# The last seven query blocks of each expert layer are loaded during the mixer, into buffers that the expert rows use later

### What is the reference?

```python
def first_block(...):                 # second_block: another mixer, the same experts
    x = x + mixer(rmsnorm(x, norm_mix_g)) @ w_out
    x = x + peer(rmsnorm(x, norm_ffn_g), peer_wq, peer_subkeys, peer_u, peer_v)
    return rmsnorm(x, final_norm_g)

def block(xb):                        # 128 tokens of peer
    q = (xb @ wq).reshape(t, PEER_HEADS, 2, PEER_DQ // 2)        # wq: 1024 x 2048
    s = jnp.einsum('thpd,hpkd->thpk', q, subkeys)
    s_top, i_top = lax.top_k(s, K)                               # K = 16
    cand = (s_top[:, :, 0, :, None] + s_top[:, :, 1, None, :]).reshape(t, PEER_HEADS, K * K)
    c_top, c_idx = lax.top_k(cand, K)
    e = i1 * N_KEYS + i2                                         # from i_top, c_idx
    g = jax.nn.softmax(c_top, axis=-1)
    ue, ve = jnp.take(u, e, axis=0), jnp.take(v, e, axis=0)
    act = jax.nn.gelu(jnp.einsum('thkd,td->thk', ue, xb), approximate=False)
    return jnp.einsum('thk,thkd->td', g * act, ve)
```

### Which lines change?

The last seven blocks of `wq` (and of `wq2`) no longer pass through the ring. They go to seven fixed places of 1024 columns: one at column 31744 of the arena, two in each of `lands[7]`, `lands[8]` and `lands[9]`. SyncE issues them just ahead of the first block of `w_out` (`w_out2`), after waits on TensorE work that shows those places to be free. Splitting reads them there. In exchange the gathers have seven landing buffers at first; buffer 7 joins at gather 48, buffer 8 at 64, buffer 9 at 80, each after the blocks in it are split. A table fixed at build time (`land_of`, `land_used`) says where gather k lands and which earlier step it waits for. The scratch output of the squares moves to column 24576.

```diff
@@ -291,17 +291,45 @@
 
         behind_wa = [pieces_of[k + 1][0] for k, e in enumerate(plan) if e[0] == "wa" and plan[k + 1][0] != "wa"]
 
+
+        held_at = [region(31744, 1024), *(z[:, s:s + 1024] for z in lands[7:] for s in (0, 1024))]
+        held = {}
+        for name in ("wq", "wq2"):
+            ks = [k for k, e in enumerate(plan) if e[0] == name]
+            for n, k in enumerate(ks[-len(held_at):]):
+                held[k] = n
+        ringed = [k for k in range(len(plan)) if k not in held]
+        ring_no = {k: n for n, k in enumerate(ringed)}
+
+
+        land_of, land_used, free = [], [], [*range(7)]
+        last_use = {}
+        for k in range(NT * 8 * K):
+            if k in (48, 64, 80):
+                free.insert(0, 7 + (k - 48) // 16)
+            z = free.pop(0)
+            land_of.append(z)
+            land_used.append(last_use.get(z))
+            last_use[z] = k
+            free.append(z)
+
         def landed(k):
-            return sems[f"w_slot{k % SLOTS}"], 16 * (k // SLOTS + 1)
+            if k in held:
+                return sems[f"w_held{held[k]}"], 16 if plan[k][0] == "wq" else 32
+            return sems[f"w_slot{ring_no[k] % SLOTS}"], 16 * (ring_no[k] // SLOTS + 1)
 
         for n in range(SLOTS):
             sems[f"w_slot{n}"] = ctx.enter_context(nc.semaphore(f"w_slot{n}"))
+        for n in range(len(held_at)):
+            sems[f"w_held{n}"] = ctx.enter_context(nc.semaphore(f"w_held{n}"))
 
         bank_taken = [ctx.enter_context(nc.semaphore(f"bank_taken{b}")) for b in range(8)]
 
         def raw(p):
             k, half = pieces[p]
-            s = (k % SLOTS) * 1024 + half * 512
+            if k in held:
+                return held_at[held[k]][:, half * 512:(half + 1) * 512]
+            s = (ring_no[k] % SLOTS) * 1024 + half * 512
             return ring[:, s:s + 512]
 
         def split(p):
@@ -309,7 +337,8 @@
             return parts[:, s:s + 512], parts[:, s + 512:s + 1024]
 
         def ring_of(k):
-            return ring[:, (k % SLOTS) * 1024:(k % SLOTS + 1) * 1024]
+            s = (ring_no[k] % SLOTS) * 1024
+            return ring[:, s:s + 1024]
 
 
 
@@ -604,7 +633,7 @@
                         ys = [bank(("y", e, t, hf), (6, 2)[t] + hf) for hf in range(2)]
                     pq.wait_ge(*on(("diag", e, k)))
                     for hf in range(2):
-                        ins = pe.matmul(ys[hf][:, :], diags[:, k % 4, :], lands[k % LANDS][:, D + hf * 512:D + (hf + 1) * 512],
+                        ins = pe.matmul(ys[hf][:, :], diags[:, k % 4, :], lands[land_of[k]][:, D + hf * 512:D + (hf + 1) * 512],
                                         start=k % (8 * K) == 0, stop=k % (8 * K) == 8 * K - 1)
                         if hf == 0 and k % (8 * K) == 8 * K - 1:
                             ins.then_inc(*up("pe_y", ("y", e, t)))
@@ -928,7 +957,8 @@
             def squares(tag, i, ready):
                 aq.wait_ge(*on(ready))
                 for t in range(NT):
-                    ac.activation(junk[:, t, i * T:(i + 1) * T], xA[:, t, i * T:(i + 1) * T], ACT.Square,
+                    z = junk if tag == "mix" else region(24576, 2048, t=2)
+                    ac.activation(z[:, t, i * T:(i + 1) * T], xA[:, t, i * T:(i + 1) * T], ACT.Square,
                                   accum_out=part_sums[:, t, i:i + 1]).then_inc(*up("a_squares", (tag, "squares", i, t)))
 
             def features_hi(tag, gain, free, c2s=range(4)):
@@ -1657,7 +1687,7 @@
 
                 def dot(k):
                     t = tile_of(k)
-                    z = lands[k % LANDS][:, 0:D]
+                    z = lands[land_of[k]][:, 0:D]
                     vq.wait_ge(*on(("xg", e, t)))
                     vq.wait_ge(*on(("rows", e, k)))
                     ve.scalar_tensor_tensor(z, z, 1.0, xg[t], ALU.mult, ALU.mult,
@@ -2154,7 +2184,7 @@
             gp.dma_start(wab[:, :], d["wab"]).then_inc(*up("dma_wab", "ld_wab", 16))
             ahead(18 * 4 - PARTS + 4)
 
-            def experts(e, out_features, sk, normed_rows, final_rows, rows_uv):
+            def experts(e, wq, out_features, sk, normed_rows, final_rows, rows_uv):
                 gq.wait_ge(*on(("full", (out_features, 3))))
                 gp.dma_start(keys.rearrange("p (b c) n -> p b (c n)", b=2), sk.rearrange("b p n -> p b n")).then_inc(
                     *up("dma_keys", ("keys", e), 16))
@@ -2164,13 +2194,17 @@
                 ahead(8 * 4 - PARTS - 8)
                 for k in range(NT * 8 * K):
                     gq.wait_ge(*on(("eidx", e, k // K)))
-                    if k >= LANDS:
-                        gq.wait_ge(*on(("weighed", e, k - LANDS)))
-                    gp.indirect_dma_start(lands[k % LANDS], None, rows_uv,
+                    if land_used[k] is not None:
+                        gq.wait_ge(*on(("weighed", e, land_used[k])))
+                    for h, n in held.items():
+                        if land_used[k] is None and land_of[k] >= 7 and (plan[h][0], (n + 1) // 2) == (wq, land_of[k] - 6):
+                            for p in pieces_of[h]:
+                                gq.wait_ge(*on(("lo", p)))
+                    gp.indirect_dma_start(lands[land_of[k]], None, rows_uv,
                                           bass.IndirectOffsetOnAxis(ap=eidx[:, k:k + 1], axis=0)).then_inc(
-                        *up(f"dma_rows{k % LANDS}", ("rows", e, k), 16))
-
-            experts(1, "w_out", d["sk"], d["ffn1"], d["fin1"], d["uv"])
+                        *up(f"dma_rows{land_of[k]}", ("rows", e, k), 16))
+
+            experts(1, "wq", "w_out", d["sk"], d["ffn1"], d["fin1"], d["uv"])
 
 
 
@@ -2199,7 +2233,7 @@
             for _ in range(len(fillers) - EARLY - 1):
                 item()
             ahead(8 * 4 - PARTS + 4)
-            experts(2, "w_out2", d["sk2"], d["ffn2"], d["fin2"], d["uv2"])
+            experts(2, "wq2", "w_out2", d["sk2"], d["ffn2"], d["fin2"], d["uv2"])
 
 
 
@@ -2210,14 +2244,23 @@
                 sp.dma_start(xA[:, :, i * T:(i + 1) * T], d["x"][:, :, i * T:(i + 1) * T]).then_inc(
                     *up(f"dma_x{i}", ("ld_x", i), 16))
             for k, (name, i, whole) in enumerate(plan):
-                if k >= SLOTS:
-                    if plan[k - SLOTS][2]:
-                        sq.wait_ge(*on(("whole", k - SLOTS)))
-                    for p in pieces_of[k - SLOTS]:
+                if k in held:
+                    continue
+                if k in (plan.index(("w_out", 0, False)), plan.index(("w_out2", 0, False))):
+                    for h in range(4):
+                        sq.wait_ge(*on(("full", ("aT", 1, h)) if name == "w_out" else ("full", ("OB", h // 2, h % 2))))
+                    for h, n in held.items():
+                        if plan[h][0] == ("wq" if name == "w_out" else "wq2"):
+                            sp.dma_start(held_at[n], d[plan[h][0]][plan[h][1]]).then_inc(*up(f"w_held{n}", None, 16))
+                if ring_no[k] >= SLOTS:
+                    before = ringed[ring_no[k] - SLOTS]
+                    if plan[before][2]:
+                        sq.wait_ge(*on(("whole", before)))
+                    for p in pieces_of[before]:
                         sq.wait_ge(*on(("lo", p)))
                 if (name, i) == ("w_in2", 0):
                     sq.wait_ge(*on(("rows", 1, NT * 8 * K - 1)))
-                sp.dma_start(ring_of(k), d[name][i]).then_inc(*up(f"w_slot{k % SLOTS}", None, 16))
+                sp.dma_start(ring_of(k), d[name][i]).then_inc(*up(f"w_slot{ring_no[k] % SLOTS}", None, 16))
             for t in range(NT):
                 for hf in range(2):
                     s = slice(hf * 512, (hf + 1) * 512)
```

### What does the profiler show before the change?

One profiled execution on the slowest core, in us unless ns is written; L12 is line 12 of the kernel. 1 busy time (PEld: TensorE's weight loads), 2 busy tenths in 40 slices (PEclk: granted clock), 3 DMA queues, 4 the chain that ended last, 5 costly groups with the idle time before them and its releaser, 6 DMA issues.

```text
span 1995.5 us, 22608 instructions
## 1 busy us (share of the span) xinstructions
PE 1698.5 (85%) x7622; PEld 1043.3 (52%) x7622; DVE 1301.0 (65%) x2852; ACT 929.8 (47%) x2422; POOL 827.6 (41%) x756
## 2 busy tenths in 40 slices
PE   7987998878887877799899999978998777877777
PEld 7985444422332222499899999964444222222222
DVE  4677766766776665557846774467766767676644
ACT  5554545444544443465525444455445444444443
POOL 3334333333333333267615474653333333333331
PEclk9999999999999999999999999999999999999999
DMA  7447999999999999654303333579999999999996
GB/s 245 138 160 281 421 421 421 421 422 421 422 421 422 421 421 422 252 159 140 104 22 107 106 106 124 183 267 421 421 421 421 422 421 422 422 421 421 422 421 277
DMA packets 102053, 637.61 MB, mean 320 GB/s; under 512 B 11264, under 2 KB 12544, under 8 KB 36144
## 3 DMA queue, kind: packets, MB, share of 16 engines
q0 software_dynamic: 75216, 543.73, 65.7%
q1 hardware_dynamic: 26720, 92.43, 14.3%
HBM read 635.07 MB, written 1.05 MB: 319 GB/s over the span
## 4 chain that ended last, share of the span: by engine, by line
PE 40%; DMA 34%; DVE 13%; ACT 9%; issue 3%; POOL 1%; SPq 0%; DVEq 0%; ACTq 0%; POOLq 0%
DMA arena<-in_uv,arena 29%; PE pb L607 18%; DMA spare<-in_uv,arena 5%; PE pb L360 5%; PE pb L362 5%; PE pb L361 5%; ACT arena L1055 3%; DVE arena L1663 3%; PE pb L433 1%; PE pb L743 1%; PE pb L734 1%; DVE parts L1315 1%; ACT arena L1050 1%; ACT L1047 1%; ACT L1043 1%
## 5 line engine op out<-in xcount | busy, mean ns | idle before, releaser
L607 PE MATMUL pb<-arena 128*128 128x512 f32 x1848 | 914.3, 626 | 217.3 <-ACT arena L1055 216.4
L1663 DVE SCALAR_TENSOR_TENSOR arena<-arena,pb 128x1024 f32<-128x1024 f32 x462 | 563.2, 1220 | 361.6 <-DMA arena<-in_uv,arena 361.4
L2169 POOL DMA_INDIRECT arena<-in_uv,arena x462 | 437.0, 946 | 723.7 <-PE pb L607 680.7
L607 PEld LDWEIGHTS pb<-arena 128*128 128x128 f32 x1848 | 324.6, 193 | 770.6 <-ACT arena L1055 508.2
L2147 POOL TENSOR_TENSOR parts<-ring,parts 128x512 fp32r<-128x512 f32 x222 | 329.2, 1504 | 327.1 <-ACT parts L905 325.8
L1047 ACT ACTIVATE arena<-arena 128x1 f32<-128x1 f32 x512 | 103.3, 202 | 617.7 <-DVE arena L1663 564.1
L905 ACT ACTIVATE parts<-ring 128x512 fp32r<-128x512 f32 x328 | 198.6, 627 | 223.2 <-PE pb L362 200.7
L360 PE MATMUL pb<-xl,parts 128*128 128x256 f32 x704 | 222.6, 316 | 11.2 <-POOL parts L2147 4.7
L1055 ACT ACTIVATE arena<-cst,arena 128x128 f32<-128x128 f32 x512 | 205.5, 401 | 47.8 <-PE pb L607 0.8
L361 PE MATMUL pb<-xh,parts 128*128 128x256 f32 x704 | 202.2, 287 | 0.0
L362 PE MATMUL pb<-xh,parts 128*128 128x256 f32 x704 | 202.0, 287 | 0.0
(11 more groups left out here) (294 smaller groups left out, 1738.6 us busy)
## 6 DMA issues: line engine op xcount, KB each, us to landing
ring<-in_w_in SPq DMA_DIRECT2D x108, 512.0 KB, 3.6
ring<-in_wq SPq DMA_DIRECT2D x32, 512.0 KB, 4.5
ring<-in_w_out SPq DMA_DIRECT2D x16, 512.0 KB, 3.7
arena<-in_uv,arena POOLq DMA_INDIRECT x462, 20.2
ring<-in_wa SPq DMA_DIRECT2D x8, 512.0 KB, 4.2
ring<-in_wb SPq DMA_DIRECT2D x8, 512.0 KB, 3.7
arena<-in_sk POOLq DMA_DIRECT2D x2, 1024.0 KB, 6.9
arena<-in_tail POOLq DMA_DIRECT2D x1, 1280.0 KB, 10.8
```

The source lines that it names most:

```text
L607: ins = pe.matmul(ys[hf][:, :], diags[:, k % 4, :], lands[k % LANDS][:, D + hf * 512:D + (hf + 1) * 512], start=k % (8 * K) == 0, stop=k % ...
L1663: ve.scalar_tensor_tensor(z, z, 1.0, xg[t], ALU.mult, ALU.mult, accum_out=hidden[:, k:k + 1]).then_inc(*up("v_dot", ("dot", e, k)))
L2169: gp.indirect_dma_start(lands[k % LANDS], None, rows_uv, bass.IndirectOffsetOnAxis(ap=eidx[:, k:k + 1], axis=0)).then_inc(*up(f"dma_rows{k ...
```

### What were the times without the change?

| | before |
|---|---|
| median of 3 runs | 1997.65 us |
| runs | 1994.5 to 1997.79 us |
| the profiled execution | 1997.27 us, span 1995.5 us |
| TensorE busy | 1698.5 us (85%) |
| VectorE busy | 1301.0 us (65%) |
| ScalarE busy | 929.8 us (47%) |
| GpSimd busy | 827.6 us (41%) |
| moved by DMA | 637.61 MB, mean 320 GB/s |
| of it, gathers (software queue) | 543.73 MB |
| granted TensorE clock, mean | 0.98 |

### What happened to the run time?

New time over old: 0.9957, so close to no change.

The changed kernel takes 1989.45 us (median of six runs, 1986.04 to 1990.37) against 1997.35 us for the kernel before, measured beside it. The ratio is 0.9957 with a 95% interval of 0.9947 to 0.9968: faster by 7.9 us in the medians. The prediction was 1986.5 us with a range of 1981 to 1995 us.

A forecast was written before the change was run, and what follows sets the result against it. The prediction took DMA traffic at 421 GB/s to bound each expert loop. Its terms, -15 + 1 + 4 + 2, gave -8 us at the pessimistic end and -15 at the other; likeliest -11, so 1986.5 us, 8 times in 10 between 1981 and 1995.

The forecast's parts named there:

- each loop would be 7.5 us shorter: Expert loops: six of seven moved query blocks load while gathers run; 6 x 0.524 MB at 421 GB/s, 15 us in all.
- The price set on the landing buffers: Start of each expert loop: seven buffers instead of ten until gather 48 leave DMA idle 2 us a layer.
- The argument for steady state: Expert loops: about 5 us from landing to release, seven buffers cycling in 17.4 us, so 12 us of queued gathers suffice.
- The 13 us that the prediction had for this: Loop start: first buffer release at about 183 us, 13 us after the first gather, making the supply of gathers thin.
- The 1 us a layer charged to a nearly full TensorE: First 80 steps of each expert loop: TensorE, nearly full there, may add 1 us a layer.
- The price of the burst: Mixers, ahead of w_out: 3.7 MB, 8.7 us, mostly hidden behind four ring slots and six pieces; 1 us allowed.
- the likeliest gain forecast: Whole kernel: the likeliest change in time was -11 us, between sums of -8 and -15 us.
- the pessimistic end: Whole kernel: the saving of 15 us less all charges, -15 + 1 + 4 + 2 = -8 us.
- The strongest case against: First 48 loop steps: seven buffers starve the queue, costing 10 us a layer against 7.5 won; 2003 us; chance of slower 0.08.

### Why the time fell by 7.9 us, and where the prediction was off

**Main cause: 3.1 MB a layer no longer load while the DMA engines are the limit, and that saved 15 us.** The prediction said that the expert loops are bound by DMA at 421 GB/s, and that six of the seven moved blocks loaded inside them, so that each loop would be 7.5 us shorter. This held. The trace of before has six query-block issues from 172.9 to 246.8 us, after the first gather at 170.2 us. Six blocks of 0.524 MB at 421 GB/s are 7.5 us; the loops went from 656.16 to 648.29 us and from 668.54 to 661.36 us, 7.9 and 7.2 us, and a second pair of traces gave 7.9 and 7.6 us. In layer 2 there are six as well. With only the last three blocks taken out the loops shortened by 2.6 and 4.1 us, and the kernel took 1992.01 us against 1998.37 us. Of these 15 us the burst that moves the blocks took back 3.7 us in the traces, and the rest of the two mixers, whose computation the change leaves alone, was another 3.7 to 3.9 us longer, most of it TensorE at a lower granted clock.

**The price set on the landing buffers was too high.** The prediction charged 2 us a layer for idle DMA at the start of a loop with seven buffers instead of ten. With the seven-buffer table alone and all blocks back in the ring the kernel took 1998.35 us against 1998.37 us, and the loops kept their lengths within 0.4 us. The argument for steady state was right, 20.2 us from issue to landing was mostly queueing: with the change the gathers of 200 to 300 us landed after 12.0 us in the median instead of 19.7 us, at the same 421 GB/s. The start is not different, because seven gathers of 2.49 us are 17.4 us of work, and the first release comes about 12 us after the first issue (173.57 to 185.77 us), with others close behind. The 13 us that the prediction had for this were a misreading: the eleventh gather of the kernel before went out at 183.25 us after an idle time of 0.30 us that is no wait for a buffer, so its buffer was free by then, and 183 us is only the latest moment at which that can have happened. The price is not nothing in every execution, either: in three of the twelve loops that began with seven buffers, each time after a stretch with a granted clock of 0.83, the DMA dropped below 421 GB/s. It moved 409 GB/s from 200 to 250 us with three blocks moved, and from 1350 to 1400 us 402 GB/s with the burst of layer 2 cut and 414 GB/s with the moved loads put one behind each w_out load. The first two of these loops were about 1 us longer than those without a dip would have been. In the four loops with ten buffers there is no such dip, though in the first trace of before the clock was 0.83 to 0.87 at the same places. That the slower TensorE released the buffers too late fits these traces; no run here tested it. The 1 us a layer charged to a nearly full TensorE was not there either: from 200 to 300 us TensorE was busy 92.57 us where it had been 92.43 us, while 42 gathers were issued in place of 39.

**The price of the burst was set too low.** The prediction allowed 1 us for the 3.7 MB issued ahead of the output projection, on the ground that four ring slots and six split pieces would hide it. In layer 1 they do, as no wait for such a block is in the trace. In layer 2 the kernel runs through the blocks faster (before the change the eight w_out loads are issued within 20.9 us there, against 35.3 us in layer 1), and the first w_out2 block came late: ScalarE waited 7.4 us for it, TensorE then waited 4.1 us where it had waited 1.8 us, and the end of the mixer, from the first wb load to the first gather of layer 2, took 85.83 us instead of 82.13 us. Of these 3.7 us 2.3 are idle time of TensorE; the other 1.4 are the same 609 recorded matmuls taking 79.3 us instead of 77.9 us, as the granted clock was 0.90 and 0.93 in the 20 us around and after the wait. With those loads cut to 1/64 it took 82.14 us and the kernel 1984.27 us; with the loads put one behind each w_out block, all bytes moved, it took 82.15 us and the kernel 1983.26 us, 15.1 us below the kernel before. These two kernels gained 14.1 and 15.1 us, the change 7.9 us; the burst explains 3.7 us of that difference, and the rest, 2.5 to 3.5 us, is not traced to a stretch. The loads were issued on one hardware queue in which the burst stood first. The Trainium skill, "DMA: Bandwidth & Descriptors", section "Queues, rings and completion order", says that each DMA engine consumes the descriptors of one row in ring order; by that rule a block behind seven others waits for most of their transfer, and the trace agrees: from 1262 to 1290 us weight loads landed up to 11.3 us after issue, against 5.0 us at most before.

**The sum.** Here the start is the stretch up to the first gather of layer 1, and the middle is that from the end of loop 1 to the first wb load of mixer 2. Loops -15.05 us, burst +3.70 us, start +3.35 us, middle +0.50 us: -7.5 us between the first two spans. The second pair gives -15.5, +3.75, +0.83 and +2.84: -8.1 us. The last two terms lie in stretches whose computation the change leaves alone; only the layer 1 burst is new there. Their lengths vary from trace to trace, the start from 170.22 to 174.39 us, longest in the trace of the kernel that has only the seven-buffer table and no moved block, and the middle from 416.10 to 421.40 us. So the terms that belong to the change come to about -11.5 us.

That the likeliest gain forecast, 11 us, lies near this was luck. The full charges, 6 us for the landing buffers and TensorE and 1 us for the burst, gave the pessimistic end of 8 us, and the likeliest value counted 4 of the 7 us. In truth the 6 us were next to nothing and the 1 us was 3.7 us. That the measured 7.9 us lies at the pessimistic end is luck too, since the rest of it came from stretches that the prediction put at nothing.

**The start and the middle.** In both traces of the change the two together are 592.5 and 592.8 us, in both of before 588.7 and 589.1 us. TensorE has the same matmuls there (4352 or 4353 in the record), but is busy with them for 546.1 and 546.3 us against 543.5 and 543.9 us. So 2.3 to 2.6 of the 3.7 to 3.9 us are matmuls at the lower clock, and 1.1 to 1.5 us are more idle time. In the middle this shows over all eight traces: from the shortest (416.10 us) to the longest (421.40 us) the busy time of the same 3183 recorded matmuls grows from 392.4 to 397.4 us, 5.0 of the 5.3 us. In the first 50 us of this stretch the granted clock is 0.97 in the three traces that take 416.1 to 416.9 us and 0.90 in the five that take 418.5 to 421.4 us. The kernel without the layer 2 burst runs the same instructions as the change up to that point and took 589.8 us with 543.9 us busy, so neither the layer 1 burst nor the change as such sets the clock. Why it falls in one trace and not in another stays open, and so does the idle time of about 1 us.

**The strongest case against** was that seven buffers starve the queue and the kernel ends at 2003 us. The kernel with the seven-buffer table and no moved block, at 1998.35 us against 1998.37 us, excludes it; starvation was seen only as the three dips above.

### What carries over to other kernels?

In a stage where the DMA share is 1.0, the worth of moving a transfer out of it can be estimated as its bytes over the measured rate; here the loops gave 15.1 and 15.5 us of the 15 us so estimated. The place it is moved to has to be priced by its queue. A burst ahead of urgent loads can delay them by most of its own transfer time (7.4 us of 8.7 us in layer 2), even in a stretch where the DMA share had been 0.58 on average, and it matters where nothing else hides it: in layer 1 it delayed nothing. Spreading the same loads between the urgent ones made them free here (82.15 us instead of 85.83 us). Landing buffers beyond what covers the time from landing to release mostly hold queued requests; a time from issue to landing of many transfers (20.2 us against 2.49 us) was the sign of it here. What they also hold is slack: with seven, the DMA ran short in three of twelve loops after TensorE's clock had dropped, and with ten in none of four.

Differences of a few us in 2000 are best compared stage by stage, with TensorE's busy time and granted clock beside each length: the gain of 15 us in the loops and the loss of 3.7 us repeat within 0.5 us between traces, while the other stretches vary by up to 5 us.

### What did the runs show of the hardware?

Up to seven gathers of 1 MB in flight moved 421 GB/s like ten, apart from dips to between 402 and 414 GB/s over 50 us in three of twelve loops. In loop 1 of the kernel before, ordinary weight loads issued by SyncE into that saturated traffic landed after 8.3 us in the median, the gathers after 20.2 us, so the weight loads did not wait behind the queued gathers. The Trainium skill, "DMA: Bandwidth & Descriptors", section "Issuing engines are not separate DMA queues", says that transfers of all issuers run on the same 16 engines and interleave; the 8.3 us beside 20.2 us and the 421 GB/s in total agree with that.

After the same wait of 4.9 us of TensorE, ending between 116.96 and 119.89 us, the granted clock stood at 0.50, the lower of its two levels (1.2 of 2.4 GHz), in all eight traces, while TensorE was busy without a pause. Over the 8 us from the end of the wait it was 0.79 and 0.82 on average in two traces and 0.61 to 0.66 in six. With such differences at other places of the mixer (0.85 against 1.00 from 70 to 80 us in the two traces of one kernel) the start of the kernel (to the first gather) varied by up to 4.2 us and the stretch from the end of loop 1 to the first wb load by up to 5.3 us, about half and two thirds of what the whole change brought.
